# Three reorderings in the router and the expert loop of a two-block transformer kernel

## The diff under test

It moves work at three places and removes one copy of a table. In the router, `place(0)` comes ahead of the inverse root and the scaled row of tile 2. At the start of the experts, VectorE splits the first rows' low part right behind the low part of the first weight unit, ahead of the second unit's; the shares are no longer copied to SBUF as a table, but read from PSUM for the round at hand, behind the second unit's low part, and the copy at the end of the round is gone. At the last expert, VectorE makes and splits `h` ahead of the last unit's low part, and ScalarE makes the last unit's high part ahead of scaling the expert before.

```diff
@@ router, VectorE
                 select(0)
-                invert(2)
-                row(2)
                 place(0)
                 add_half(0)
 ...
                 dve.tensor_tensor(rstd[:, last:T], m.halves[:, 0:1], m.halves[:, 1:2], ALU.add).then_inc(sum_added, 1)
+                invert(2)
+                row(2)
                 logit(2)
 ...
-                dve.wait_ge(shares_tabled, 1)
-                then(dve.tensor_copy(m.slot_share[:, 0:ROUNDS, :].rearrange("p r e -> p (r e)"), PS[:, 7, 0:ROUNDS * E]))
-                dve.tensor_copy(m.share_now[:, :], m.slot_share[:, 0, :]).then_inc(weight_ready, 1)
@@ experts
+            shares = PS[:, 7, 0:ROUNDS * E].rearrange("p (r e) -> p r e", e=E)
@@ experts, ScalarE
                     for n in range(E):
+                        after = up_unit(n) + 2
+                        if n == E - 1:
+                            hi(after + 1)
                         if n:
                             y_out(n - 1)
-                        after = up_unit(n) + 2
 ...
                         else:
-                            hi(after + 1)
                             h_out(n)
@@ experts, VectorE
                     lo(0)
+                    rows_out(0)
                     lo(1)
-                    rows_out(0)
+                    dve.wait_ge(shares_tabled, 1)
+                    dve.wait_ge(y_made, E * r + 1)
+                    dve.tensor_copy(share[:, :], shares[:, bass.ds(r, 1), :].rearrange("p r e -> p (r e)")
+                                    ).then_inc(weight_ready, 1)
                     lo(2)
                     lo(3)
                     rows_out(1)
 ...
                         else:
                             lo(after)
-                            lo(after + 1)
                             gate_up(n)
                             h_out(n)
+                            lo(after + 1)
                     dve.wait_ge(y_free, E * r + E + 2)
 ...
-                    dve.wait_ge(y_made, E * r + E + 1)
-                    dve.tensor_copy(share[:, :], m.slot_share[:, bass.ds(r + 1, 1), :].rearrange("p r e -> p (r e)")
-                                    ).then_inc(weight_ready, 1)
```

More of the change, by code:

```diff
@@ L1877, in expert_memory @@
             m.slot_index = sb("slot_index", [P, ROUNDS + 1, E], U32)
-            m.slot_share = sb("slot_share", [P, ROUNDS + 1, E])
             m.index = sb("expert_index", [P, E], U32)
@@ L1919, in route @@
             index_ready = sem("expert_index_ready")
-            weight_ready = sem("expert_weight_ready")
             u0 = U_DA_OUT
@@ L2250, in _ @@
                 dve.memset(m.slot_index[:, ROUNDS, :], 0)
-                dve.memset(m.slot_share[:, ROUNDS, :], 0.0)
                 dve.wait_ge(exped, 3)
@@ L2267, in _, with run_experts @@
                 ins.then_inc(weighted_out, 1)
-                dve.wait_ge(shares_tabled, 1)
-                then(dve.tensor_copy(m.slot_share[:, 0:ROUNDS, :].rearrange("p r e -> p (r e)"), PS[:, 7, 0:ROUNDS * E]))
-                dve.tensor_copy(m.share_now[:, :], m.slot_share[:, 0, :]).then_inc(weight_ready, 1)
-            return counted, index_ready, weight_ready, rows_stored, x_stored
-        def run_experts(block, m, counted, index_ready, weight_ready, rows_stored, x_stored):
+            return counted, index_ready, shares_tabled, rows_stored, x_stored
+        def run_experts(block, m, counted, index_ready, shares_tabled, rows_stored, x_stored):
+            weight_ready = sem("expert_weight_ready")
             landed = m.landed
```

## The program it belongs to

```python
def hier_moe(x, w_group, b_group, w_router, b_router, w_gate, w_up, w_down):
    logit_g = (xt @ w_group + b_group).astype(F32)
    prob_g = jax.nn.softmax(logit_g, -1)
    g_sel = jnp.argmax(logit_g, -1)
    ...
    top_v, top_i = lax.top_k(jax.nn.softmax(logit_e, -1), TOP_K_IN_GROUP)
    top_v = top_v / jnp.sum(top_v, -1, keepdims=True)
    ...
    for g in range(N_GROUPS):
        e = slice(g * EXPERTS_PER_GROUP, (g + 1) * EXPERTS_PER_GROUP)
        h = jax.nn.silu(jnp.einsum('nd,edf->nef', xt, w_gate[e])) * jnp.einsum('nd,edf->nef', xt, w_up[e])
        h = h * combine[:, g, :, None].astype(h.dtype)
        y = y + jnp.einsum('nef,efd->nd', h, w_down[e])
```

## Where the time went without the edit

| | us |
|---|---|
| median of 3 runs | 1577.47 |
| lowest and highest | 1574.33, 1578.65 |
| the profiled execution's own time | 1572.86 |
| its span in the profile | 1571.0 |
| TensorE (PE) busy | 1505.6 (96%) |
| VectorE (DVE) busy | 779.9 (50%) |
| ScalarE (ACT) busy | 674.1 (43%) |

### One profiled run, no edit

One profiled execution on the slowest core, in us unless ns is written; L12 is line 12 of the kernel. 1 busy time (PEld: TensorE's weight loads), 2 busy tenths in 40 slices (PEclk: granted clock), 3 DMA queues, 4 the chain that ended last, 5 costly groups with the idle time before them and its releaser, 6 DMA issues.

```text
span 1571.0 us, 19018 instructions
## 1 busy us (share of the span) xinstructions
PE 1505.6 (96%) x7399; PEld 1245.2 (79%) x7399; DVE 779.9 (50%) x941; ACT 674.1 (43%) x853; POOL 78.9 (5%) x57
## 2 busy tenths in 40 slices
PE   8899999999899999999999999999889789999996
PEld 8888888888787788888888887788557678888874
DVE  6433323232566335232332216335773679898884
ACT  5322222212355424222222124433772368777773
POOL 0000000000000000000000000000130012111210
PEclk9999999999999999999999999999998889999998
DMA  6123222232230032322223232232131379999993
GB/s 242 60 101 107 82 105 92 96 107 94 81 108 28 8 114 81 107 83 103 100 87 108 92 109 81 98 107 81 57 140 76 144 276 383 384 394 395 382 381 87
DMA packets 36207, 226.18 MB, mean 144 GB/s; under 512 B 5271, under 2 KB 5527, under 8 KB 11824
## 3 DMA queue, kind: packets, MB, share of 16 engines
q1 hardware_dynamic: 31392, 212.06, 35.9%
q0 software_dynamic: 4608, 13.22, 3.6%
q10 hardware_dynamic: 144, 0.03, 0.0%
HBM read 215.22 MB, written 13.63 MB: 146 GB/s over the span
## 4 chain that ended last, share of the span: by engine, by line
PE 53%; DVE 5%; DMA 3%; ACT 2%; issue 2%; DVEq 0%; ACTq 0%; SPq 0%; POOLq 0%
PE PS L255 16%; PE PS L257 16%; PE PS L256 16%; DMA eraw<-experts 3%; PE PS L1642 1%; PE PS L1662 1%; ACT WEH L2399 1%; PE PS L2332 1%; PE PS L1653 1%; DVE da_flat L1716 1%; DVE WL L250 1%; DVE WEL L2461 1%; PE PS L1982 1%; PE PS L1453 0%; PE PS L2355 0%
## 5 line engine op out<-in xcount | busy, mean ns | idle before, releaser
L250 DVE TENSOR_TENSOR WL<-raw,WH 128x2048 fp32r<-128x2048 f32 x93 | 214.0, 2301 | 432.8 <-ACT WH L245 432.8
L255 PE MATMUL PS<-AH,WL 128*128 128x512 f32 (+1 forms) x768 | 286.7, 373 | 4.3 <-DVE AL L303 4.3
L256 PE MATMUL PS<-AL,WH 128*128 128x512 f32 (+1 forms) x768 | 286.0, 372 | 0.0
L257 PE MATMUL PS<-AH,WH 128*128 128x512 f32 (+1 forms) x768 | 285.9, 372 | 0.0
L245 ACT ACTIVATE WH<-raw 128x2048 fp32r<-128x2048 f32 x93 | 177.6, 1910 | 241.2 <-PE PS L257 241.2
L2461 DVE TENSOR_TENSOR WEL<-eraw,WEH 128x2048 fp32r<-128x2048 f32 x96 | 217.3, 2287 | 21.7 <-ACT WEH L2399 21.4
L2399 ACT ACTIVATE WEH<-eraw 128x2048 fp32r<-128x2048 f32 x96 | 182.4, 1915 | 35.1 <-DMA eraw<-experts 24.5
L255 PEld LDWEIGHTS PS<-AH,WL 128*128 128x128 f32 x768 | 145.6, 190 | 29.7 <-DVE AL L303 4.5
L257 PEld LDWEIGHTS PS<-AH,WH 128*128 128x128 f32 x768 | 145.5, 189 | 25.0
L256 PEld LDWEIGHTS PS<-AL,WH 128*128 128x128 f32 x768 | 145.6, 190 | 24.8
L255 PE MATMUL PS<-WH,AL 128*128 128x512 f32 (+2 forms) x416 | 156.3, 376 | 7.7 <-DVE WL L250 7.7
(11 more groups left out here) (317 smaller groups left out, 2112.7 us busy)
## 6 DMA issues: line engine op xcount, KB each, us to landing
eraw<-experts SPq DMA_DIRECT2D x96, 1024.0 KB, 15.6
raw<-stream SPq DMA_DIRECT2D x94, 1024.0 KB, 4.8
out<-X SPq DMA_DIRECT2D x5, 512.0 KB, 2.7
moe_rows<-moe_rows_g SPq DMA_DIRECT2D x5, 512.0 KB, 2.7
X<-x SPq DMA_DIRECT2D x4, 512.0 KB, 5.4
ffn_row<-rows SPq DMA_DIRECT2D x2, 512.0 KB, 9.2
final_row<-rows SPq DMA_DIRECT2D x2, 512.0 KB, 5.9
cst<-consts SPq DMA_DIRECT2D x1, 739.5 KB, 13.6
```

Source lines behind the costliest of these rows:

```text
L250: dve.tensor_tensor(WL[:, u % SLOTS, :], raw[:, u % SLOTS, :], WH[:, u % SLOTS, :].bitcast(F32), ALU.subtract).then_inc(unit_lo, 1)
L255: pe.matmul(acc, lhs_lo, rhs_hi, start=start, stop=False)
L256: pe.matmul(acc, lhs_hi, rhs_lo, start=False, stop=False)
L257: return pe.matmul(acc, lhs_hi, rhs_hi, start=False, stop=stop)
```

## Expected

TensorE was taken to bound the expert loop. Terms 0.5 + 2.6 + 1.65 + 0.15 = 4.9 us, plus 0.8 us for the clock, gave 1577.5 - 5.7 = 1571.8 us, range 1567.5 to 1576.

## Measured

New time over old: 0.9952, so close to no change.

| | before | changed |
|---|---|---|
| median, us | 1574.83 (5 runs; the first three gave 1577.47) | 1568.86 (5 runs) |
| lowest and highest, us | 1574.33, 1578.65 | 1566.41, 1570.29 |
| the profiled execution, its span, us | 1572.86, 1571.0 | 1566.41, 1564.3 |
| mean granted clock of it | 0.979 | 0.981 |

The ratio is 0.9952, with a 95% interval of 0.9933 to 0.9971: faster by 0.3 to 0.7%, some 7.5 us by the ratio and 6.0 between the medians. Forecast was 1571.8.

A forecast was written before the change was run, and what follows sets the result against it.

The forecast's parts named there:

- the router's term: Router: the placing can move about 0.5 us earlier, with tile 2's scaled row put into a VectorE gap.
- the 0.8 us for the clock at the end: End of kernel: a shorter idle stretch may keep TensorE's clock up, matmuls at 0.23 not 0.43 us; counted 0.8 us.
- Start, 2.6 us from no longer waiting for the share table: Experts' start: the rows' low part waits only for ScalarE's rows part and so starts 2.6 us earlier.
- Everything behind moves with it: Behind the router's placing: all later work comes earlier by the same 0.5 us; with the experts' start, 3.1 us.
- Last expert, 1.65 us, and the last copy, 0.15 us: Last expert: h first wins back 1.65 us of TensorE's 2.3 us wait; the removed last copy gives 0.15 us.
- TensorE bounds the expert loop: Expert loop: TensorE sets its time, and the change acts where TensorE waits for VectorE.
- The way to no gain: Expert loop: if the weight stream's end stays put, 3.1 us are lost, about 1575 us; chance of within 0.3%: 0.35.

## Afterwards

### Why the prediction was nearly right in size and wrong in what bounds the loop

The measured cause: the kernel became faster because at three places work and a wait on VectorE that delayed TensorE were taken out of the way: a scaled row ahead of the placing in the router, the wait for the share table at the start of the experts, and the low part of the last weight unit ahead of the last h. In the traces they gave about 1.0 us in the router, 2.6 at the start of the experts and 1.5 at the last expert. Router and start together, with the last expert as before, measured 4.3 us by the ratio to the kernel before (0.9973, interval 0.9956 to 0.9991), and the last expert's order alone 5.2 us (0.9967, interval 0.9948 to 0.9986); all three measured 7.5 us (0.9952, interval 0.9933 to 0.9971). The first two need not add up to the third: each has an interval of some 3 us to either side. The router's part was not run by itself. Besides the kernels before and after, six variants were profiled once each; where five kernels are set against three below, the variants are sorted by which order they have at the place in question. An expert's h is its gate result times its up result.

- **The starting point.** The forecast was 1577.5 - 5.7 = 1571.8 us; measured was 1568.9. Of these 2.9 us, 2.6 are the starting point: 1577.47 was the median of three runs, that of five is 1574.83, and two later sets of 19 runs gave 1575.3 and 1575.6. The gain of 5.7 stands against 6.0 between the medians and 7.5 by the ratio. That the sum of terms comes this close is in part luck: the router's term was too small by at least 0.5 us, and the 0.8 us for the clock at the end is smaller than what that stretch varies by between executions.
- **Router, 0.5 us from placing ahead of the scaled row.** The placing (VectorE turns ranks into places) came 0.04 us behind the rank matmul's end instead of some 0.6, so 0.6 us. From tile 1's scaled row to the share weights it was 0.97 us, since the 32 small router matmuls behind it also went from 4.61 to 4.22 us as the clock fell later among them. The term was too small: from the rank matmul to the share weights the five kernels with the old router order took 20.35 to 20.58 us and the three with the new one 18.65 to 19.37, so 1.0 us at least. The row itself fitted into a gap, as was said.
- **Start, 2.6 us from no longer waiting for the share table.** Measured 2.59 from the share weights to the first gate product. Which half does it was not foreseen: reading the shares from PSUM without the reordering brought all of it (9.21 us for this stretch, against 11.80), the reordering alone 2.2 (9.60 us).
- **"Everything behind moves with it"** held only with both parts together. With the start alone, 1.1 of the 2.6 us were lost at once: TensorE's matmuls stayed at 0.43 us for 5.6 us instead of 3.4, and the kernel measured 0.9991 (0.9976 to 1.0006), not clear of no change. With the router's part too the clock rose 3.4 us behind the first gate product again, and the first h moved by all 3.5 us. The eight traces agree: from the first gate product to the first h it took 16.4 to 16.6 us in the three with a change of the start and the old router, and 15.3 to 15.5 in the five others. Why the slow stretch was shorter with the new router order was not tested.
- **Last expert, 1.65 us, and the last copy, 0.15 us.** The last two h were 16.56 to 16.60 us apart in the five kernels with the old last order and 15.05 to 15.07 in the three with the new one: 1.5 us. TensorE's longest wait for h fell from 2.3 to 0.8 us. The copy took 0.17 us of the end before; the last stretch became 0.08 us shorter.
- **0.8 us for a clock kept up at the end.** It measured 0.87 in the profiled run, but the reason given, a shorter idle stretch ahead of the last products, is not shown: the start alone, with its wait of 2.3 us unchanged, showed the same gain, the last order alone 2.5, and router and start none (28 matmuls in 7.97, 6.38 and 9.04 us, 8.85 before). Over all traces the 28 matmuls took 7.97 to 9.04 us in the five kernels with the old last order and 6.38 to 7.97 in the three with the new one, so the forecast's direction may be right, but the groups touch and one execution of each kernel does not settle it. As it varies by more than its size from execution to execution, it belongs into the width of the range rather than into the sum. The Trainium skill, "TensorE: Matmul & The Clock Gate", Part 1 on the HAM clock gate, says that the number of slow matmuls varies between runs of the same kernel; these traces agree as far as different kernels can show it: of the matmuls at the end none ran at 0.43 us in one and six to eleven did in others.
- **"TensorE bounds the expert loop"**, on which the sum rested, is the step that was wrong. It does so for about ten experts at 17.7 us each. Then an expert takes 18 to 19 us up to the last, because the units of weights arrive that slowly while the DMA engines are busy all the time (share 1.02 and 384 to 392 GB/s between 1290 and 1500 us). The test: with four refills of the weight buffer held back at the start and nothing else changed, the loop from first to last h grew by 9.45 us of a possible 12.4 (four refills of 3.1 us), each expert but the last took 18.4 to 19.2 us from the second on (17.7 in the first ten of the changed kernel), and the kernel took 9.7 us more than the changed one. The Trainium skill, "DMA: Bandwidth & Descriptors", section Bandwidth, gives 425 GB/s for a 16 MB load by a core that streams alone; in these traces the stream, mixed with gathers and scatters, stayed some 9% below.
- **The way to no gain.** The prediction named the stream of weights as the way by which the start's gain could be lost, leaving about 1575 us, and answered that the stream moves too, since its refills wait for low parts. That was the right rival, and the answer fits the traces, but it needs sharpening. In the traces it is not the first refill that counts. Between the fourth and the fifth the queue runs dry (before, the fourth's first packet left at 1273.4 us and the fifth's at 1281.0, where a refill in the busy stream takes 3.1), as the fifth waits for a low part that comes behind the first gate products. From there on the DMA engines stay busy. That low part started at 1277.53 us before and 1273.43 after: 4.1 us earlier, the first h as well, and the last h 6.5, of which 1.5 belong to the last order. The other 0.9 us lie in the experts before the last, whose pace varied by more than that between executions (265.1 to 268.2 us from first to last h in the five kernels with the old last order). What made the stream slower or faster was not tested, and that the low part of the fifth refill sets the end was read from the traces and not tested by itself.
- From the last scaling to the copy of the index behind the final scatter it took 0.74 us more in the profiled run; this lies behind all of the change, and was 8.1 to 8.8 us in all the traces.

### What to carry to other kernels

Look at the distance between equal events of a loop (here the h of each expert), not only at the share of a busy engine: a loop that goes from 17.7 to 18.7 us for each expert has probably changed its bound (holding the refills back tested it here), and whatever is moved ahead of it pays only if the new bound's own start moves too. When two edits take away the same wait, test each alone; here one of the two was enough. For terms of a microsecond in a kernel of 1.5 ms, measure in the trace between events around the change, and compare several executions, as the run-to-run spread of several microseconds hides them, and take the base from enough runs: here the base was off by 2.6 us, more than a third of the gain.

### What the runs showed of the hardware

- At the start of the experts the moment at which the clock rises did not follow the first product at a fixed distance: 2.9 to 3.4 us behind it in five kernels, 5.3 to 5.7 in three, with 0.43 us for each matmul before the rise and 0.23 behind it. With the start alone, a gain of 2.6 us at an engine whose clock was still low lost 1.1 of it.
- Behind a wait for h of 0.8 us and the 1.5 us before the last down products the clock stayed up in one execution (28 matmuls in 6.38 us) and fell in two others (7.96 and 7.97 us).
- VectorE reads the shares straight from PSUM in the expert loop at no cost that the trace shows: the copy of 128x16 took 0.17 us, as the one from SBUF had.
